# Routing, experts and layer embedding of a transformer layer in one block

**Profile.** The page is one execution under the profiler, slowest core; times in us unless marked ns, Lnnn a source line. Parts: engine busy times, 40 slices in busy tenths (PEclk is TensorE's granted clock), DMA queues, the critical chain, the costliest instruction groups (busy, mean ns, idle before and its releaser), DMA issues. The chain is left out here.

```text
span 1430.6 us, 19209 instructions
## 1 busy us (share of the span) xinstructions
PE 1269.8 (89%) x7208; PEld 916.6 (64%) x7208; DVE 577.7 (40%) x1020; ACT 503.2 (35%) x1057; POOL 133.6 (9%) x181
## 2 busy tenths in 40 slices
PE   4899999999798999888879997199999999829997
PEld 3678788888455666555535555187887777617775
DVE  4634564200354455787622223412222222254553
ACT  4523222211455555576633331022222112133443
POOL 6210000000000000000060000221111111021100
PEclk9999999999999999999989998599999999959999
DMA  7523344213635665624588210558988888633221
GB/s 255 175 84 106 109 152 142 86 60 131 232 127 154 202 203 148 217 93 116 192 222 244 97 59 30 179 167 256 259 240 240 248 246 258 240 119 107 96 84 48
DMA packets 100454, 229.67 MB, mean 161 GB/s; under 512 B 22873, under 2 KB 50532, under 8 KB 94239
## 3 DMA queue, kind: packets, MB, share of 16 engines
q1 hardware_dynamic: 77599, 161.78, 35.0%
q0 software_dynamic: 16448, 54.35, 13.5%
q10 hardware_dynamic: 6336, 12.58, 3.1%
HBM read 172.92 MB, written 57.71 MB: 161 GB/s over the span
## 5 line engine op out<-in xcount | busy, mean ns | idle before, releaser
L406 PE MATMUL zp<-w_low,x_high 128*128 128x512 f32 x432 | 175.8, 407 | 20.0 <-DVE w_low L530 17.3
L1589 PE MATMUL exp_gu<-exp_xT,exp_wgu 128*128 128x208 f32 x1024 | 188.4, 342 | 0.6 <-ACT exp_xT L1643 0.6
L1589 PEld LDWEIGHTS exp_gu<-exp_xT,exp_wgu 128*128 128x128 f32 x1024 | 181.8, 192 | 8.6 <-issue 7.5
L406 PE MATMUL zp<-w_high,x_low 128*128 128x512 f32 x432 | 172.2, 399 | 0.0
L406 PE MATMUL zp<-w_high,x_high 128*128 128x512 f32 x432 | 171.9, 398 | 0.0
L1600 PE MATMUL exp_yp<-exp_wd,exp_hid 128*104 128x512 f32 x256 | 115.2, 604 | 4.6 <-DVE exp_hid L1679 4.6
L935 PE MATMUL heads_turn<-ident,heads_prob 128*128 128x128 f32 x626 | 92.9, 281 | 24.5 <-ACT heads_probT L1007 24.0
L406 PEld LDWEIGHTS zp<-w_low,x_high 128*128 128x128 f32 x432 | 82.2, 190 | 39.4 <-issue 17.3
L482 ACT ACTIVATE z<-zp,ssx 128x512 f32<-128x512 f32 x54 | 37.2, 688 | 186.2 <-PE zp L406 185.0
L1007 ACT ACTIVATE heads_probT<-heads_turn 128x512 f32<-128x512 f32 (+2 forms) x136 | 71.9, 546 | 80.5 <-PE heads_turn L935 80.3
L406 PEld LDWEIGHTS zp<-w_high,x_high 128*128 128x128 f32 x432 | 82.1, 190 | 20.1
(11 more groups left out here) (288 smaller groups left out, 1913.0 us busy)
## 6 DMA issues: line engine op xcount, KB each, us to landing
exp_wgu<-in_w_gu SPq DMA_DIRECT2D x16, 2048.0 KB, 14.6
exp_wd<-in_w_ed POOLq DMA_DIRECT2D x16, 1024.0 KB, 12.8
scratch_grouped<-mix_zeros POOLq DMA_DIRECT2D x32, 416.0 KB, 25.2
scratch_grouped<-exp_y SPq DMA_DIRECT2D x16, 832.0 KB
h<-in_w_in ACTq DMA_DIRECT2D x12, 1024.0 KB, 6.8
scratch_qkT<-ring SPq DMA_DIRECT2D x36, 256.0 KB, 2.3
heads_ckT<-in_cache_kT SPq DMA_DIRECT2D x9, 1024.0 KB, 5.2
heads_cv<-in_cache_v SPq DMA_DIRECT2D x9, 1024.0 KB, 5.0
```

What stands on the lines that cost most here:

```text
L406: mm = pe.matmul(zp[:, U % 3, :], xs[:, k, n * P:n * P + P], ws[g % 2][:, k, :], start=(k == 0 and i == 0), stop=(k == KD - 1 and i == 2))
L1589: mm = pe.matmul(gu[:, u, part, BS * f:BS * f + BS], wgu[u][:, k, DE * part + P * f:DE * part + P * f + P], xT[u][:, k, :], start=(k == 0 ...
```

**Timings so far.**

| | before |
|---|---|
| median of 3 runs | 1432.77 us (1432.32 to 1434.95) |
| profiled execution | 1432.2 us, span 1430.6 us |
| PE busy | 1269.8 us, 89% |
| DVE busy | 577.7 us, 40% |
| ACT busy | 503.2 us, 35% |
| POOL busy | 133.6 us, 9% |

**Task.**

```python
def finish_layer(h, outs, p_i, ...):
    ...
    h = h + merged @ w_out
    y = hier_moe(rms_norm(h, norm_ffn).reshape(b * t, D_MODEL), w_rg, b_rg, w_re, b_re, w_eg, w_eu, w_ed)
    h = h + y.reshape(b, t, D_MODEL).astype(h.dtype)
    gate = jax.nn.sigmoid((rms_norm(h, norm_ple) @ w_ple_gate).astype(jnp.float32))
    return h + ((p_i @ w_ple).astype(jnp.float32) * gate).astype(h.dtype)
```

**Modification.**

`experts` and `embedding` become one block, `moe`. In it:

- The gate weights (4 MB) and the norm's gains, now as columns, are loaded during `mixing`, into the room that the first stage's weights had. ScalarE makes the high part, scaled by the gain, during routing; VectorE makes the low part before the first expert block.
- h itself is turned, not the normed rows: the gain lies in the weights, and the row's scale 1/rms goes into the sigmoid as its scale. GpSimd works that scale out as a power of -0.5.
- Both sigmoids are ScalarE's own function.
- The counting patterns (iota) and their copies as floats are made by GpSimd in `mixing`.
- The embedding products of the first 5 tiles are done right behind the last expert block, and copied from PSUM to SBUF by ScalarE; the others follow after the gates of tiles 0 to 3.
- The second block's up weights wait for the first block's rows.
- The tiles of the embedding are unrolled, and the last pair of expert blocks stands outside the loop.

```diff
 def mixing(...):
+                    if n in (2, 4):
+                        i = n // 2 - 1
+                        sp.dma_start(wg_raw[i], gv[:, :, 512 * i:512 * i + 512]).then_inc(gate_loaded, 16)
...
+                pool.iota(counts_i["lane"][:, :], pattern=[[0, 1]], base=0, channel_multiplier=1).then_inc(iotas, 1)
+                pool.wait_ge(iotas, 1)
+                for n in counts_i:
+                    pool.tensor_copy(counts[n][:, :], counts_i[n][:, :])
...
 sync:
+                        if isinstance(b, int) and b == 1:
+                            sp.wait_ge(x_loaded[0], 32)
                         wait(sp, upped, b - 1, own)
...
+                    if last == "past":
+                        wait(sp, upped, b - 1, own)
+                        sp.dma_start(wp, a["w_ple"].rearrange("(k p) n -> p k n", p=P)).then_inc(wp_loaded, 16)
+                        sp.dma_start(pT, a["pT"][0:8].rearrange("i p k n -> p i k n")).then_inc(p_loaded, 16)
...
 gpsimd:
+                def gather_rows(n):
+                    wait(pool, added, n - 1)
+                    for k in two:
+                        pool.indirect_dma_start(out=rows[n % 2][:, k, :], out_offset=None, in_=dram["grouped"],
+                                                in_offset=bass.IndirectOffsetOnAxis(ap=slots[:, k, n:n + 1], axis=0))\
+                            .then_inc(gathered[n % 2], 16)
+                def scale(n):
+                    s = Steps(pool, scale_chain, n)
+                    pool.wait_ge(squared, n + 1)
+                    s.then(pool.tensor_scalar(rstd[:, n:n + 1], ssq[:, n:n + 1], 1.0 / D, EPS, ALU.mult, ALU.add))
+                    pool.tensor_tensor(rstd[:, n:n + 1], rstd[:, n:n + 1], counts["root"][:, :], ALU.pow).then_inc(scaled, 1)
...
 tensor:
+                def ple(n):
+                    pe.wait_ge(p_loaded if n < 8 else p_last_loaded, 16)
+                    for half in two:
+                        wait(pe, ple_copied, 2 * n + half - 1)
+                        for k in range(KP):
+                            mm = pe.matmul(yp[:, half, :], pT[:, n % 8, k, :], wp[:, k, 512 * half:512 * half + 512],
+                                           start=(k == 0), stop=(k == KP - 1))
+                        mm.then_inc(pled_half, 1)
...
+                pe.wait_ge(wp_loaded, 16)
+                pe.wait_ge(y_taken, 2 * YC * pairs)
+                for n in range(EARLY_PLE):
+                    ple(n)
+                pe.wait_ge(split_low, 2 * KD)
+                turn_rows(0)
+                for n in range(NT):
+                    gate(n, 0)
+                    if n + 1 < NT:
+                        turn_rows(n + 1)
+                    gate(n, 1)
+                    if EARLY_PLE + n < NT:
+                        ple(EARLY_PLE + n)
...
 scalar:
-                        log_sigmoid_parts(act, gu[:, uu, 0, 0:FT * BS], logs[:, :], s, logged, c["one"][:, :])
-                        act.wait_ge(summed, bb + 1)
-                        act.activation(sig[:, :], logs[:, :], ACT.Exp).then_inc(expd, 1)
+                        act.activation(sig[:, :], gu[:, uu, 0, 0:FT * BS], ACT.Sigmoid).then_inc(opened, 1)
...
+                def square(n):
+                    act.wait_ge(added, n + 1)
+                    wait(act, squared, n)
+                    act.activation(sq, h[:, n, :], ACT.Square, accum_out=ssq[:, n:n + 1]).then_inc(squared, 1)
+                def open_gate(n):
+                    act.wait_ge(gated, n + 1)
+                    act.wait_ge(scaled, n + 1)
+                    wait(act, finished, n - 1)
+                    act.activation(gate_e[n % 2], gu[:, n % 2, :, :].rearrange("p a n -> p (a n)"), ACT.Sigmoid,
+                                   scale=rstd[:, n:n + 1]).then_inc(gate_opened, 1)
...
+                act.wait_ge(gate_loaded, 16 * 3)
+                for i in two:
+                    for k in range(KD):
+                        act.activation(wg_high[i][:, k, :], wg_raw[i][:, k, :], ACT.Copy, scale=g_ple[:, k:k + 1])\
+                           .then_inc(split_high, 1)
...
 vector:
+                def split():
+                    for i in two:
+                        for k in range(KD):
+                            dve.wait_ge(split_high, KD * i + k + 1)
+                            dve.scalar_tensor_tensor(out=wg[i][:, k, :], in0=wg_raw[i][:, k, :], scalar=g_ple[:, k:k + 1],
+                                                     in1=wg_high[i][:, k, :].bitcast(F32), op0=ALU.mult, op1=ALU.subtract)\
+                               .then_inc(split_low, 1)
...
+                add(0)
+                lower(0)
                 for n in range(NT):
+                    if n + 1 < NT:
+                        add(n + 1)
+                        lower(n + 1)
+                    finish(n)
```

More of the change, by code:

```diff
@@ L49 @@
 SLOTBLOCKS = 2 * PAIRS + 2
+COUNTS = (("desc", 4), ("step", NT), ("block", 2 * SLOTBLOCKS), ("row", ROWS), ("tile", NT), ("lane", 1))
+EARLY_PLE = 5
 EPS = 1e-6
@@ L1210, in mixing @@
         logits_ready = sem("logits_ready")
+        counts_i = {n: sb(n + "_i", [P, w], mybir.dt.int32) for n, w in COUNTS}
+        iotas = sem("iotas")
         zero_made = sem("zero_made")
@@ L1379, in _ @@
                 pool.wait_ge(zeroed, 16 * 4 * (PAIRS - LEAST_PAIRS))
[L1382 to L1389, removed]
-    with ExitStack() as ctx:
[L1394 to L1398, removed]
-        SB2 = 2 * SLOTBLOCKS
[L1400 to L1440, removed]
@@ L1441, in experts, with moe @@
+def moe(nc, c, a, dram, h, logits, gates, slots, owner, x_stored, wg_raw, wg, g_ple, counts, gate_loaded):
+    with ExitStack() as ctx:
+        sb = lambda n, s, d=F32: ctx.enter_context(nc.sbuf_tensor("moe_" + n, s, d))
+        ps = lambda n, s: ctx.enter_context(nc.psum_tensor("moe_" + n, s, F32))
+        sem = lambda n: ctx.enter_context(nc.semaphore("moe_" + n))
+        two = range(2)
+        U32 = mybir.dt.uint32
+        SB2 = 2 * SLOTBLOCKS
         FT = DE // P
+        KP = DP // P
@@ L1442, in experts @@
         TG = KD // 2
         YC = 4
[L1444 to L1448, removed]
+        ge, gs, t4, gh, le, l2, oh1, oh2 = (sb(n, [P, NT, 4]) for n in ("ge", "gs", "t4", "gh", "le", "l2", "oh1", "oh2"))
+        m1, m2, pg, w1, den = (sb(n, [P, NT]) for n in ("m1", "m2", "pg", "w1", "den"))
@@ new lines, in moe @@
+        with nc.sbuf_tensor("moe_y", [P, 4 * D], F32) as taken:
+            spare = lambda lo, n: taken[:, lo:lo + n]
+        hT_both = sb("hT", [P, 4 * D], F32R)
+        t16, M1, M2 = (spare(NT * NE * i, NT * NE).rearrange("p (n g e) -> p n g e", n=NT, g=NG) for i in range(3))
+        M, pos = (spare(NT * NE * i, NT * NE).rearrange("p (n e) -> p n e", n=NT) for i in (3, 4))
+        cmp = spare(NT * NE * 5, NT * NE).rearrange("p (e n) -> p e n", e=NE)
+        S = spare(NT * NE * 6, (NT + 1) * NE).rearrange("p (n e) -> p n e", n=NT + 1)
@@ new lines, in moe @@
+        cnt, nb, cum, start = (sb(n, [P, NE]) for n in ("cnt", "nb", "cum", "start"))
+        bown = sb("bown", [P, SLOTBLOCKS])
+        half_ = sb("half", [P, 1])
+        slotf, part, row = (sb(n, [P, 2, NT]) for n in ("slotf", "part", "row"))
+        part_i = sb("part_i", [P, 2, NT], mybir.dt.int32)
+        token_f = sb("token_f", [ROWS, SB2])
+        table = sb("table", [ROWS, SB2], U32)
+        index = sb("index", [ROWS, 2, 2], U32)
+        lane, tiles = counts["lane"], counts["tile"]
@@ new lines, in moe @@
+        room = sb("room", [P, 16 * D])
+        cols = lambda lo, n: room[:, lo:lo + n]
+        wgu = [cols(4 * D * u, 4 * D).rearrange("p (k f) -> p k f", k=KD) for u in two]
+        wd = [cols(8 * D + 2 * D * u, 2 * D).rearrange("p (f n) -> p f n", f=FT) for u in two]
+        xg = [cols(12 * D + 2 * D * u, 2 * D)[0:ROWS, :].rearrange("p (t n) -> p t n", t=2) for u in two]
+        wp = cols(0, 2 * D).rearrange("p (k n) -> p k n", k=KP)
+        pT = cols(2 * D, 2 * D).rearrange("p (i k n) -> p i k n", i=8, k=KP)
@@ new lines, in moe @@
+        pq = cols(4 * D, 6 * D).rearrange("p (n d) -> p n d", n=6)
+        rows = [cols(10 * D + 2 * D * u, 2 * D).rearrange("p (k n) -> p k n", k=2) for u in two]
+        yo = cols(14 * D, 2 * D).rearrange("p (u n) -> p u n", u=2)
+        turned_x = sb("xT", [P, 2 * KD * BS])
+        xT = [turned_x[:, KD * BS * u:KD * BS * u + KD * BS].rearrange("p (k n) -> p k n", k=KD) for u in two]
+        half_words = lambda lo, n: turned_x[:, lo:lo + n // 2].bitcast(BF16)
+        at_row = half_words(0, 2 * NT * ROWS).rearrange("p (k n r) -> p k n r", k=2, n=NT)
@@ L1449, in experts @@
+        at_part = half_words(NT * ROWS, 2 * NT * SB2).rearrange("p (k n b) -> p k n b", k=2, n=NT)
+        token = half_words(NT * (ROWS + SB2), 4 * NT * SB2).rearrange("p (k n i b) -> p k n i b", k=2, n=NT, i=2)
+        at = NT * (ROWS + 3 * SB2)
+        bcmp = turned_x[:, at:at + SLOTBLOCKS * NE].rearrange("p (b e) -> p b e", b=SLOTBLOCKS)
+        sq = turned_x[:, 0:D]
```

(129 more changed lines are left out.)

300 lines of the change are left out of this document (64 added, 236 removed).

**Predicted.** TensorE's queue was taken as the bound, with gains only where it stands still and in work moved there. Terms from routing, last block, embedding and tail summed to about 33 us, giving 1400 us, range 1391 to 1411.

**After the run.** Change in run time: -2.3%.

The kernel after the change takes 1399.68 us (median of 4 runs, 1398.6 to 1400.65); the kernel before, on the same chip, 1432.55 us. The ratio is 0.9769, with a 95% interval of 0.9752 to 0.9786: 33 us less, where 33 were forecast. The profiled execution took 1400.65 us, the slowest of the four. Its span is 1399.0 us, 31.6 us shorter than the span before.

The account below looks back on a forecast made before the run.

Parts of the forecast that it names:

- counting patterns off the start of routing: Start of routing: the wait for the patterns and seven VectorE steps turning them to floats both go, about 2 us.
- first gathered rows sooner: Start of the experts: holding back the second block's weights may bring the rows, landing at 927.9, forward; counted 1 us.
- last expert block, shorter sigmoid and clock: Last block: one sigmoid cuts the 4.6 us hole to about 2, less of the down product runs slow; 3.5 us.
- last copy to first gate product, 28.3 to 19.6: Embedding's start: five early products, 17.2 us, fill the time; the gate comes at about 19.6 us, 8.7 saved.
- first gate product to end of last gate, 135.1 to 121.9: Embedding: 13.7 us from four products instead of eight, 2 from the slow start, against 2.5 for waits.
- end behind the last gate: Tail, last gate to the final addition's end: becomes a sigmoid and two VectorE steps, 4.6 us saved.
- four embedding products fewer: Embedding after the early five: TensorE does four products where eight stood before the last gate's end, 13.7 us gained.
- a faster start: First gate products: 2 us gained from the slow start at 1284.2.
- three waits: Embedding: last three turns wait for finish and addition behind each other on VectorE, some 0.85 us each, 2.5 lost.
- the 8 to 10 of my expectation: Sigmoids alone on the kernel before: gains at last expert block, its down product's clock and the end, 1423 to 1425 us.
- The reason given for the first rows: Start of the experts: holding back the second block's weights may bring the first gathered rows forward, counted 1 us.

Follow-up runs that it names:

- the second kernel with the old layout: On the kernel before the change, both sigmoids alone made ScalarE's own function: 1428.53 us, ratio 0.9988.

**Why the prediction was right.**

It said that TensorE's queue is the path and that the gain lies where that queue stands still, and gave 1400 us; the kernel took 1399.7 us instead of 1432.6. Where the gain lies came out as said. That the sum met the time to within 0.3 us is partly luck: its terms were off by up to 2.7 us, two pieces were not in it, and the errors cancelled.

**The main cause** is that TensorE waits less behind the last expert block, and that less stands behind its last product. From the end of the last up product to the end of the last addition the trace shows 186.8 us before (1240.8 to 1427.6) and 158.2 us after (1237.8 to 1396.0): 28.6 of the 31.6 us by which the span fell. The largest single part are the five embedding products: they run while the last block's result is stored and gathered again, when TensorE has nothing else. With these alone put back behind their gates the kernel took 1416.2 us, 16.5 us more by the medians and 18 by the ratios; the products' own time is 17.2 us.

Term by term, us in the two traces:

| step of the prediction | forecast | measured |
|---|---|---|
| counting patterns off the start of routing | 2 | 2.2 |
| first gathered rows sooner | 1 | 2.8 |
| last expert block, shorter sigmoid and clock | 3.5 | 5.2 |
| last copy to first gate product, 28.3 to 19.6 | 8.7 | 8.4 (to 20.0) |
| first gate product to end of last gate, 135.1 to 121.9 | 13.2 | 10.5 (to 124.6) |
| end behind the last gate | 4.6 | 4.5 |
| not in the sum: first up products at a higher clock 0.8, turns of a block that does not exist 1.4 | 0 | 2.2 |
| stages ahead of routing | 0 | -4.3 |
| sum | 33.0 | 31.6 |

Each measured term is a difference between the same two marks in both traces; the sum is taken before rounding.

- **The hole behind the experts.** Before, VectorE could not add the first rows until 1275.2 us, since the split of the gate weights began only when the stage boundary was passed (ScalarE at 1262.8, 6.9 us after the last copy) and took until then; another 3.1 us went from the additions to the normed row (square, logarithm, exponential, product). In one block the additions start when the rows land, 13.8 us after the last copy instead of 19.3, and h is turned as it is. The stage boundary was not put back alone, so its share is read from the traces and not shown by a run. That the weights are split early matters little by itself. With the split put behind the experts in the one block, it ran while the store and the gather were on their way, and the kernel took 1402.6 us, 3 to 5 more. The 2.4 us by which its first gate came later come from the gather: GpSimd needed 4.38 us to issue it beside VectorE's split, against 1.02 without, and 1 us of that was made up behind it. The Trainium skill ("GPSIMD Engine Reference", section "Specifications") says that GpSimd shares its SBUF interfaces with VectorE, with contention for VectorE instructions with two SBUF inputs; the trace agrees, with this 4.38 against 1.02 us, though beside the same work early in the expert stage single issues took 1.53 us.
- **Between the gates** the forecast, 13.7 us for four embedding products fewer and 2 for a faster start less 2.5 for three waits, was 2.7 us too good. The gate products took 5.60 us for a half where they had taken 5.46 to 5.49, 18 halves: 2.3 us, a loss that no term had. The three waits for the rows of the last tiles measured 0.9 us each, as forecast (0.85).
- **The short sigmoid** was counted as a gain at two places, 8 us with the clock. That was right for the change as made, but hid what it carries. VectorE's order, with a tile's finishing steps ahead of the additions of the next tile but one, puts the sigmoid into a ring with TensorE's turn. With sigmoids built again from five steps (without the row's scale in the gate's minimum) the kernel took 1437.5 us, slower than before; with the same sigmoids and the additions ahead of the finishing steps 1403.3 us. So the order costs 34 us with the long sigmoid and, by the trace, only the three waits, 2.8 us, with the short one. Without the ring, the long sigmoids cost 9.9 us in the trace at the last expert block and at the end, of which 4.0 come back between the gates; the time was 4 to 5 us above that of the change as made.
- **The short sigmoid could not have given its gain alone.** On the kernel before it brought 1.7 us by the ratio and 2.7 by the medians (1428.5), not the 8 to 10 of my expectation, though the last expert block alone was 5.1 us shorter: ScalarE then changes its function table before the logarithm and again before the exponential of a row's scale, 1.28 us each and on the path at the first two tiles (3.3 us lost), and at the end the last embedding product is waited for. In the change as made the scale is GpSimd's, and no such load stands in the embedding; and with the products done earlier only the sigmoid and two steps stand behind the last gate, 3.7 us instead of 8.25 (6.6 with the five products put back). The Trainium skill ("ScalarE: Activation LUTs", section "What ACT_TABLE_LOAD costs") gives about 1283 ns for a load and 1380 ns of draining beside it; the trace agrees on the load and shows no draining: the logarithm starts 1.30 us after the load does.
- **The reason given for the first rows fell.** The forecast said that holding back the second block's weights may bring them forward. With the hold taken out the first turn came 34.3 us after the last logits, within the 34.2 to 35.6 us of five kernels with it. Before the change it was 39.8 us, and 38.7 in the second kernel with the old layout, of which 2.2 are the counting patterns. The other 1 to 3 us lie in the gather itself: from its first issue to the first turn it was 10.3 and 9.0 us in the two kernels with the old layout and 6.9 to 8.3 in the six with the new one. What makes it shorter was not tried and stays open.
- **Loss ahead of routing.** The last logits end at 888.1 and 888.8 us in two kernels with the old layout of memory, and at 888.6, 889.0, 889.2, 889.8, 890.6 and 892.4 in six with the new one; the 892.4 is the profiled execution after the change. Most of the 4.3 us is scatter between executions; up to 1.5 us, the distance of the means, may belong to the layout.

So the errors of the terms nearly cancelled: the gains ahead of the embedding that were missed stand against the slower gate products and the loss ahead of routing.

**What to carry to other kernels.**

Where a stage ends in a store and a gather that the next stage waits for, look for products of the next stage that need neither, and put as many of them there as the round trip is long: here 17.4 us of products against 16.4 us from the last copy to the added rows, which cost nothing there and 16 to 18 us behind. Only five and none were tried. When an engine serves two tiles in turn, put what the next product needs ahead of what only ends a tile: otherwise each step of the ending, here the sigmoid, becomes part of a ring with the matrix engine, and its length is paid once for each tile. A part that is worth little alone can be what another part needs, so undo the parts one by one as well as adding one alone.

**What was not expected of the hardware.**

- GpSimd's issue of an indirect transfer took 4.38 us instead of 1.02 us while VectorE split the weights, an operation on two tensors in SBUF, and ended 0.9 us after VectorE's last one. In the kernel before, an issue beside its split took 4.38 us too. With the same work on VectorE early in the expert stage, single issues took only 1.53 us; the difference was not tried.
- With the chip's own sigmoid in the program, a table load stood between a logarithm and an exponential that had followed each other without one (0.33 us from one start to the other before, 1.60 us then).
- The same gate products, 24 of 128x512, took 5.46 to 5.49 us before the change, 5.60 after it and 5.53 in the kernel with built sigmoids and the additions ahead, all at a granted clock of 1.00; the kernels differ in where their tiles lie. The cause was not tried.
- With the built sigmoids and the ring, TensorE stood idle for 5.4 us in each of the late rounds of 20 us; its granted clock there had a mean of 0.88, and a round took about 2.3 us more, beside the longer sigmoid.
